# One 512-column matmul for high weights with high and low tokens, in a two-block transformer kernel on one core

## The chip, the cores and the metric

The kernel runs on one core of a Trainium2 chip. The metric is the device time in microseconds. Beside it stands one profiled execution, from which all rows below are taken.

## What is computed

Two transformer blocks one after the other on 256 tokens of width 2048, in float32. What matters here is that nearly all of the work is products of a token matrix with a weight matrix:

```python
h = rms_norm(x, mix_pre_g[l]);  proj = h @ w_in[l]              # 2048 x 7168
x = x + rms_norm(jnp.concatenate([o_da, o_hg], -1) @ w_out[l], mix_post_g[l])
qx = h @ w_cq[l];  kv = m @ w_ckv[l];  x = x + rms_norm(o @ w_co[l], cross_post_g[l])
gate, up = jnp.split(h @ w_ffn_in[l], 2, axis=-1)               # 2048 x 11264
x = x + rms_norm((jax.nn.silu(gate) * up) @ w_ffn_out[l], ffn_post_g[l])
```

The second block has its own input projection (w_in_2), two branches (w_branch_a_2, w_branch_b_2), w_out_2 and a feed-forward of the same size. Between the products stand a differential attention, two chunked linear recurrences (HGRN2 and gated linear attention), a cross attention and a pooling mixer.

## The kernel before, in words

**Split in high and low.** The products are made from numbers in the format fp32r. Each float32 weight tile in RAW is copied by ScalarE into RH (high, rounded to fp32r), and VectorE (for some tiles GpSimd) makes RL = RAW - RH (low). The tokens are split in the same way when they are normalised: AH and AL for one set, BH and BL for the other. A product is the sum of three: high by high, high by low and low by high.

**Slots.** The weights arrive in 961 slots of 512 KB (one of 128 KB). The SyncE queue issues one DMA per slot into one of NR = 3 buffers of RAW (L2036) as soon as the slot three before it has been made low. High and low tiles have NH = 4 buffers each; ScalarE and VectorE work LA = 3 slots ahead of TensorE (`upto`). TensorE waits for the low tile of a slot (`wait_low`), multiplies it, and counts it in s_slot. A slot of 512 columns holds two rows of 128 inputs.

**Groups.** A group is 512 output columns with all its inputs: 8 slots where the depth is 2048. A group's sums fill two PSUM banks, a unit. In the first mixer, the cross attention and the second mixer two units (4 banks) take turns, in the feed-forwards four (8 banks).

- by_feature (82 groups, 640 slots; output features on the partitions): the weights are the stationary operand, and 256 token columns stream. Each 128 x 128 piece of weights has three matmuls of 256 columns: low weights with high tokens, high weights with high tokens, high weights with low tokens.
- by_token (the rest, 320 slots; tokens on the partitions): tokens are stationary, and 512 weight columns stream, again three matmuls each.
- LR is a group of 16 columns in one slot, made like by_feature.

```python
mm(o, lo[:, j, cs], H[:, k, :], k == 0 and c % 2 == 0, False)
mm(o, hi[:, j, cs], H[:, k, :], False, False)
t = mm(o, hi[:, j, cs], L[:, k, :], False, end)
```

**Evictions.** Each engine's program is one list in a fixed order. At the last slot of a by_feature group VectorE waits for that slot, multiplies the two banks by the row scale RR in one operation of 1024 elements per partition (`rowed`), and counts s_free_v; only after that, in its program, does it make the low tile four slots on. Gates then go on to ScalarE (Silu, Sigmoid); in the feed-forward an up group is followed by the product with the gate on VectorE, a high copy on ScalarE and a low tile on VectorE.

**Side work.** The attention, the recurrences, the pooling and the row scales are generators (`Sides`) that are put between slots: `sides.behind(i)` runs what is due after slot i, and slot numbers are what each piece is due at. So a slot number sets the place of all side work on every engine.

**Norms.** At five places (ahead of the groups q0, cq, Fg0, K0, Hg0; the list NORMED) the whole of x is transposed by TensorE (L426), and high and low tokens are made from PSUM (norm). The first group behind a norm takes input k as soon as its low tokens are there (`ready`). The row scale comes later: `row_task` makes it while that group is multiplied, ScalarE copies it to RR after slot 6 of the group, and the eviction of the group waits for it (s_rr).

## Time and profile before

| | us |
|---|---|
| median of 3 runs | 2925.64 (2925.23 to 2925.99) |
| the profiled execution, its own time | 2927.0 |
| its span from first to last instruction | 2925.2 |
| busy: TensorE matmul | 2884.4 |
| busy: TensorE weight load | 2709.9 |
| busy: VectorE | 1626.3 |
| busy: ScalarE | 1314.6 |
| busy: GpSimd | 190.1 |

The profiled execution took 1.8 us more than its span, and 1.4 us more than the median of the runs. Matmuls are pipelined: the duration of one in the profile (some 0.28 us for 256 columns) is longer than its distance to the next, so a rate is read from starts, or from the chain of waits, which gives a stretch's length and its count of matmuls. "PEclk" and "clock" are the granted TensorE clock as a share of 2.4 GHz. The DMA share is that of 16 DMA engines. AR is a pool of working memory (activations, recurrences, evicted sums), SP and ST are small scratch tiles, and EYE is the identity of the transposes.

### The profile page before, as it was taken

The numbers are of one execution on the slowest core, as the hardware profiler recorded it, in microseconds if no ns is written. First come the engines' busy times: TensorE is split into PE (matmuls) and PEld (weight loads), VectorE is DVE, ScalarE is ACT, GpSimd is POOL, SyncE is SP. The second block draws the span as 40 slices with busy tenths as digits, with TensorE's granted clock in tenths as the row PEclk, the third lists the DMA queues.
The fourth block names the chain that finished last, engine by engine and source line by source line (L and its number), as shares of the span: only waits on it lengthen the run. The fifth ranks groups of instructions, "written<-read, shape, count | busy, mean of one in ns | idle before, by whom it ended". The sixth has DMA issues, their size and how long they took to land.

```text
span 2925.2 us, 46819 instructions
## 1 busy us (share of the span) xinstructions
PE 2884.4 (99%) x20372; PEld 2709.9 (93%) x20372; DVE 1626.3 (56%) x1682; ACT 1314.6 (45%) x1537; POOL 190.1 (6%) x109
## 2 busy tenths in 40 slices
PE   8999999999999999999999999999999999999998
PEld 8999898889989998998999988999889989998996
DVE  4667755565544554556557654555555544554555
ACT  5555444553444343345444544444454343434333
POOL 0023210110000000002221000000010000000001
PEclk9999999999999999999999999999999999999999
DMA  7554455456566656655555565665555656556654
GB/s 250 161 165 145 129 166 196 159 174 183 177 201 182 186 186 190 185 181 169 169 155 152 161 184 153 189 191 184 187 185 176 194 190 187 179 181 201 186 182 158
DMA packets 268285, 521.17 MB, mean 178 GB/s; under 512 B 18032, under 2 KB 18464, under 8 KB 267440
## 3 DMA queue, kind: packets, MB, share of 16 engines
q1 hardware_dynamic: 266464, 510.52, 56.4%
q0 software_dynamic: 1328, 7.42, 0.7%
q8 instruction: 160, 2.62, 0.4%
q14 instruction: 45, 0.37, 0.0%
q10 hardware_dynamic: 288, 0.24, 0.0%
HBM read 516.01 MB, written 2.11 MB: 177 GB/s over the span
## 4 chain that ended last, share of the span: by engine, by line
PE 96%; DVE 2%; issue 1%; ACT 0%; POOL 0%; DMA 0%; SPq 0%; DVEq 0%; ACTq 0%
PE PS L423 95%; DVE X L1316 1%; PE PS L426 1%; DVE AR L1310 1%; POOL ST L1895 0%; DMA X<-in_x 0%; ACT SP L886 0%; DVE RL L1310 0%; DVE AL L1316 0%; ACT RH L886 0%; POOL RL L1872 0%; DVE AR L1481 0%; DVE BL L1316 0%; ACT AR L886 0%; DVE ST L1313 0%
## 5 line engine op out<-in xcount | busy, mean ns | idle before, releaser
L1310 DVE TENSOR_TENSOR RL<-RAW,RH 128x1024 fp32r<-128x1024 f32 x917 | 1125.2, 1237 | 1131.5 <-ACT RH L886 1129.9
L886 ACT ACTIVATE RH<-RAW 128x1024 fp32r<-128x1024 f32 (+1 forms) x961 | 1008.9, 1059 | 1219.0 <-PE PS L423 965.4
L423 PE MATMUL PS<-AH,RL 128*128 128x256 f32 (+1 forms) x3280 | 937.0, 286 | 3.1 <-issue 2.1
L423 PE MATMUL PS<-AL,RH 128*128 128x256 f32 (+1 forms) x3280 | 929.5, 283 | 0.0
L423 PE MATMUL PS<-AH,RH 128*128 128x256 f32 (+1 forms) x3280 | 929.3, 283 | 0.0
L423 PEld LDWEIGHTS PS<-AH,RL 128*128 128x128 f32 (+1 forms) x3280 | 629.4, 192 | 7.1 <-issue 3.4
L423 PEld LDWEIGHTS PS<-AH,RH 128*128 128x128 f32 (+1 forms) x3280 | 629.4, 192 | 1.3 <-issue 0.7
L423 PEld LDWEIGHTS PS<-AL,RH 128*128 128x128 f32 (+1 forms) x3280 | 629.1, 192 | 0.3
L423 PE MATMUL PS<-BH,RL 128*128 128x256 f32 x1856 | 526.2, 284 | 0.5 <-DVE BL L1316 0.5
L423 PE MATMUL PS<-BL,RH 128*128 128x256 f32 x1856 | 525.2, 283 | 0.0
L423 PE MATMUL PS<-BH,RH 128*128 128x256 f32 x1856 | 525.2, 283 | 0.0
L423 PEld LDWEIGHTS PS<-BH,RL 128*128 128x128 f32 x1856 | 356.3, 192 | 0.9 <-DVE BL L1316 0.7
L423 PEld LDWEIGHTS PS<-BH,RH 128*128 128x128 f32 x1856 | 356.3, 192 | 0.1
L423 PEld LDWEIGHTS PS<-BL,RH 128*128 128x128 f32 x1856 | 356.3, 192 | 0.0
L423 PE MATMUL PS<-RH,AL 128*128 128x512 f32 x864 | 338.5, 392 | 0.0
L423 PE MATMUL PS<-RH,AH 128*128 128x512 f32 x864 | 336.8, 390 | 0.0
L423 PE MATMUL PS<-RL,AH 128*128 128x512 f32 x864 | 336.7, 390 | 0.0
L423 PEld LDWEIGHTS PS<-RH,AH 128*128 128x128 f32 x864 | 162.5, 188 | 34.1
L423 PEld LDWEIGHTS PS<-RL,AH 128*128 128x128 f32 x864 | 162.7, 188 | 33.5 <-issue 0.2
L423 PEld LDWEIGHTS PS<-RH,AL 128*128 128x128 f32 x864 | 162.7, 188 | 33.1 <-issue 0.2
L423 PE MATMUL PS<-RH,BL 128*128 128x512 f32 x416 | 162.3, 390 | 0.0
L423 PE MATMUL PS<-RL,BH 128*128 128x512 f32 x416 | 161.9, 389 | 0.0
(114 smaller groups left out, 1777.3 us busy)
## 6 DMA issues: line engine op xcount, KB each, us to landing
RAW<-in_w_in SPq DMA_DIRECT2D x288, 512.0 KB, 3.8
RAW<-in_w_ffn_in SPq DMA_DIRECT2D x176, 512.0 KB, 4.3
RAW<-in_w_ffn_out SPq DMA_DIRECT2D x88, 512.0 KB, 4.1
RAW<-in_w_ffn_gate SPq DMA_DIRECT2D x88, 512.0 KB, 4.0
RAW<-in_w_ffn_up SPq DMA_DIRECT2D x88, 512.0 KB, 4.2
RAW<-in_w_ffn_down SPq DMA_DIRECT2D x88, 512.0 KB, 4.0
RAW<-in_w_out SPq DMA_DIRECT2D x64, 512.0 KB, 4.3
RAW<-in_w_branch_b SPq DMA_DIRECT2D x32, 512.0 KB, 4.3
```

Of the source, the lines that this page charges most:

```text
L423: return g.matmul(o, l, r, start=start, stop=stop, skip_group_check=True)
L426: return g.transpose(o, i, ident)
L886: return g.activation(o, i, f, bias=bias, scale=scale, accum_out=accum)
L1310: return g.tensor_tensor(o, a, b, f)
L1316: return g.scalar_tensor_tensor(o, a, s, b, f0, f1)
```

## The change

High and low tokens of one input chunk now lie side by side (A_HL and B_HL, 512 columns), and in by_feature one matmul of 512 columns takes a piece of high weights with both; a second of 256 columns takes the low weights with the high tokens. The 512-column result needs a whole bank: its left half collects high by high and low by high, its right half high weights by low tokens. So a bank holds 128 output features where it held 256, and a by_feature group of 512 columns goes in two passes of 256 columns each, 4 slots per pass, with one unit per pass. Its slots are now four input rows by 256 columns, in place of two by 512: the same bytes, in runs of 1 KB in place of 2 KB.

The two halves have to be added. At the end of each pass ScalarE copies the right halves (512 elements per partition) into the place of the result and counts the new semaphore s_low_sum; VectorE adds the left halves from PSUM to it, waits for itself (`step`), and multiplies by RR: three operations of 512 elements per pass, six per group, where there was one of 1024. ckv0, which ScalarE evicted with one copy, goes the same way without the scale.

Behind a norm (NORMED) the first pass isn't evicted at its end but at the last slot of the second, since the row scale isn't there before. Slot numbers don't change, so the side work keeps its places. The transposes of the first mixer's attention output move from banks 2 and 3 to banks 4 and 5, and wait for the copy out of those (s_hoc) in place of g1's eviction. LR's three matmuls per input become two. by_token is as before.

```diff
-        AH, AL = sb("AH", [P, 16, T], F32R), sb("AL", [P, 16, T], F32R)
-        BH, BL = sb("BH", [P, 16, T], F32R), sb("BL", [P, 16, T], F32R)
+        A_HL, B_HL = sb("A_HL", [P, 16, 2, T], F32R), sb("B_HL", [P, 16, 2, T], F32R)
+        AH, AL = A_HL[:, :, 0, :], A_HL[:, :, 1, :]
+        BH, BL = B_HL[:, :, 0, :], B_HL[:, :, 1, :]
...
+        def two_parts(banks):
+            both = PS[:, banks[0]:banks[1] + 1, :]
+            return both[:, :, 0:T], both[:, :, T:2 * T]
+        def in_pass(ap, p):
+            return ap[:, 512 * p:512 * p + 512].rearrange("p (c t) -> p c t", t=T)
...
-        def group(name, w, k0, nk, c0, units, n=512):
+        def one_pass(name, w, k0, nk, c0, n, units):
             per = min(nk, 1024 // n)
             ids = []
             for k in range(k0, k0 + nk, per):
                 ids.append(len(slots))
                 slots.append((w[k * P:(k + per) * P, c0:c0 + n].rearrange("(k p) n -> p k n", p=P), per, n))
-            b = 2 * (len(groups) % units)
-            groups[name], unit[name] = ids, [b, b + 1]
+            if name in NORMED and name not in passes:
+                turns[0] = (turns[0] - 1) % 4 + 1 if units == 4 else turns[0] % 2
+            passes.setdefault(name, []).append(ids)
+            b = 2 * (turns[0] % units)
+            turns[0] = b // 2 + 1
+            unit[name, len(passes[name]) - 1] = [b, b + 1]
+        def by_columns(name, w, nk, c0, units):
+            for p in range(2):
+                one_pass(name, w, 0, nk, c0 + 256 * p, 256, units)
+        def by_tokens(name, w, k0, nk, c0, units):
+            one_pass(name, w, k0, nk, c0, 512, units)
...
+            if n[0] in "vi":
+                by_tokens(n, w_in, 0, 16, IN[n[:-1]] + 512 * int(n[-1]), 2)
+            else:
+                by_columns(n, w_in, 16, IN[n[:-1]] + 512 * int(n[-1]), 2)
...
-                    group(f"{tag}g{j}", wg, 0, 16, 512 * j, 4)
-                    group(f"{tag}u{j}", wu, 0, 16, 512 * j, 4)
+                    by_columns(f"{tag}g{j}", wg, 16, 512 * j, 4)
+                    by_columns(f"{tag}u{j}", wu, 16, 512 * j, 4)
                 for c in range(4):
-                    group(f"{tag}o{p}_{c}", wo, 4 * a, 4 * (b - a), 512 * c, 4)
+                    by_tokens(f"{tag}o{p}_{c}", wo, 4 * a, 4 * (b - a), 512 * c, 4)
...
+            for p in range(len(passes[n])):
+                free_of[n, p] = [(s_free_v, len(free_of) + 1)] * 2
+            read_v[n] = len(free_of)
+        for i, n in enumerate(by_scalar):
+            read_a[n] = i + 1
+            free_of[n, 0] = [(s_free_a, i + 1)] * 2
...
-            def by_feature(name, H, L, ready=None):
-                banks, k = unit[name], 0
-                wait_unit(name)
-                for i in groups[name]:
-                    wait_low(i)
-                    hi, lo = parts(i)
-                    per = slots[i][1]
-                    for j in range(per):
-                        if ready:
-                            g.wait_ge(*ready(k))
-                        end = i == last(name) and j == per - 1
-                        for c in range(4):
-                            o = PS[:, banks[c // 2], (c % 2) * T:(c % 2) * T + T]
-                            cs = slice(c * P, c * P + P)
-                            mm(o, lo[:, j, cs], H[:, k, :], k == 0 and c % 2 == 0, False)
-                            mm(o, hi[:, j, cs], H[:, k, :], False, False)
-                            t = mm(o, hi[:, j, cs], L[:, k, :], False, end)
-                        k += 1
-                        if j == 0:
-                            sides.behind(i - 0.5)
-                    t.then_inc(s_slot, 1)
-                    sides.behind(i)
+            def by_feature(name, HL, ready=None):
+                for p, ids in enumerate(passes[name]):
+                    banks, k = unit[name, p], 0
+                    wait_unit(name, p)
+                    for i in ids:
+                        wait_low(i)
+                        hi, lo = parts(i)
+                        for j in range(4):
+                            if ready and p == 0:
+                                g.wait_ge(*ready(k))
+                            end = i == ids[-1] and j == 3
+                            for c in range(2):
+                                cs = slice(c * P, c * P + P)
+                                mm(PS[:, banks[c], :], hi[:, j, cs], HL[:, k, :, :].rearrange("p h t -> p (h t)"),
+                                   k == 0, False)
+                                t = mm(PS[:, banks[c], 0:T], lo[:, j, cs], HL[:, k, 0, :], False, end)
+                            k += 1
+                            if j == 1:
+                                sides.behind(i - 0.5)
+                        t.then_inc(s_slot, 1)
+                        sides.behind(i)
...
-                    b = 2 + i % 2
+                    b = 4 + i % 2
                     g.wait_ge(s_hn_v, 8)
                     if i < 2:
-                        g.wait_ge(s_free_v, read_v["g1"])
+                        g.wait_ge(s_hoc, 2)
...
-            by_token("wo0", AH, AL, lambda k: (s_mxl, max(4, k // 2 + 1)))
+            by_token("wo0", AH, AL, lambda k: (s_mxl, k // 2 + 1))
...
-            def through(name, evict=None):
-                for i in groups[name]:
-                    upto(i + LA)
-                    if slots[i][1] == 2:
-                        sides.behind(i - 0.5)
-                    if evict and i == last(name):
-                        g.wait_ge(s_slot, i + 1)
-                        evict(unit[name])
-                    sides.behind(i)
+            def through(name, evict=None, home=None, guard=()):
+                for p, ids in enumerate(passes[name]):
+                    for i in ids:
+                        upto(i + LA)
+                        if slots[i][2] > 16:
+                            sides.behind(i - 0.5)
+                        if i == ids[-1]:
+                            g.wait_ge(s_slot, i + 1)
+                            if home is not None:
+                                for s, v in guard:
+                                    g.wait_ge(s, v)
+                                act(in_pass(home, p), two_parts(unit[name, p])[1]).then_inc(s_low_sum, 1)
+                        if evict and i == last(name):
+                            evict(unit[name, 0])
+                        sides.behind(i)
...
+                        through(f"{tag}g{j}", gate, SG[j % 2], [(s_hlo, count + j - 1)] if j > 1 else ())
+            through("k0", None, U(1)[:, 0:1024])
...
             def through(name, evict=None):
-                for i in groups[name]:
-                    upto(i + LA)
-                    if slots[i][1] == 2:
-                        sides.behind(i - 0.5)
-                    if evict and i == last(name):
-                        g.wait_ge(s_slot, i + 1)
-                        evict(unit[name])
-                    sides.behind(i)
+                for p, ids in enumerate(passes[name]):
+                    for i in ids:
+                        upto(i + LA)
+                        if slots[i][2] > 16:
+                            sides.behind(i - 0.5)
+                        if name in NORMED and i == last(name):
+                            g.wait_ge(s_slot, passes[name][0][-1] + 1)
+                            evict(unit[name, 0], 0, low_sum[name, 0])
+                        if evict and i == ids[-1] and (p or name not in NORMED):
+                            g.wait_ge(s_slot, i + 1)
+                            evict(unit[name, p], p, low_sum.get((name, p)))
+                        sides.behind(i)
...
-                def evict(banks):
-                    src = flat(banks).rearrange("p (c t) -> p c t", t=T)
-                    to = o.rearrange("p (c t) -> p c t", t=T)
-                    r = RR[:, 0:1, :].broadcast_to([P, 4, T])
+                def evict(banks, p, count):
+                    high = two_parts(banks)[0]
+                    to, r = in_pass(o, p), RR[:, 0:1, :].broadcast_to([P, 2, T])
+                    g.wait_ge(s_low_sum, count)
+                    step(tt(to, high, to, ALU.add))
                     g.wait_ge(s_rr, n + 1)
                     if k is None:
-                        t = tt(to, src, r, ALU.mult)
+                        t = tt(to, to, r, ALU.mult)
                     else:
-                        t = stt(to, src, k, r, ALU.mult, ALU.mult)
+                        t = stt(to, to, k, r, ALU.mult, ALU.mult)
```

On TensorE, at the start of group q0 (EYE and X: the transposes of x; AH, AL, A_HL: tokens; RH, RL: weights). Before:

```order
L426 MATMUL PS<-EYE,X 128x128 [waits x_loaded_3]
L426 MATMUL PS<-EYE,X 128x128
L423 MATMUL PS<-AH,RL 128x256 [waits norm_low_made,low_made_by_vector]
L423 MATMUL PS<-AH,RH 128x256
L423 MATMUL PS<-AL,RH 128x256
```

and now, the first two pieces of 128 features of the first input chunk, and the first of the second:

```order
L463 MATMUL PS<-EYE,X 128x128
L460 MATMUL PS<-A_HL,RH 128x512 [waits norm_low_made,low_made_by_vector]
L460 MATMUL PS<-A_HL,RL 128x256
L460 MATMUL PS<-A_HL,RH 128x512
L460 MATMUL PS<-A_HL,RL 128x256
L460 MATMUL PS<-A_HL,RH 128x512 [waits norm_low_made]
```

Three matmuls per piece of weights have become two, and the wait for the next input chunk comes after two pieces, not four.

On VectorE, around the last slot of group q0 (RL: low tiles of the slots ahead; ST: the row statistics; AR<-PS,RR: the eviction of all 512 columns). Before:

```order
L1310 TENSOR_TENSOR RL<-RAW,RH 128x1024 [waits high_made] x6
L1319 TENSOR_REDUCE ST<-ST 128x2 [waits row_squared]
L1313 TENSOR_SCALAR ST<-ST 128x2 [waits vector_step]
L1310 TENSOR_TENSOR RL<-RAW,RH 128x1024 [waits high_made] x3
L1316 SCALAR_TENSOR_TENSOR AR<-PS,RR 128x1024 [waits row_scale_ready,slot_multiplied]
```

and now:

```order
L1366 TENSOR_TENSOR RL<-RAW,RH 128x1024 [waits high_made] x6
L1375 TENSOR_REDUCE ST<-ST 128x2 [waits row_squared]
L1369 TENSOR_SCALAR ST<-ST 128x2 [waits vector_step]
L1366 TENSOR_TENSOR RL<-RAW,RH 128x1024 [waits high_made] x3
L1366 TENSOR_TENSOR AR<-PS,AR 128x512 [waits low_sum_copied,slot_multiplied]
L1372 SCALAR_TENSOR_TENSOR AR<-AR,RR 128x512 [waits row_scale_ready,vector_step]
L1366 TENSOR_TENSOR AR<-PS,AR 128x512 [waits low_sum_copied,slot_multiplied]
L1372 SCALAR_TENSOR_TENSOR AR<-AR,RR 128x512 [waits row_scale_ready,vector_step]
```

Both passes of q0 are evicted behind the low tile three slots on, one after the other, with two operations each.

## Rows read from the trace of the kernel before

**Rows 1.** The page, parts 1 and 4: busy time; the chain by engine.

```profile
PE 2884.4 (99%) x20372; PEld 2709.9 (93%) x20372; DVE 1626.3 (56%) x1682; ACT 1314.6 (45%) x1537; POOL 190.1 (6%) x109
...
PE 96%; DVE 2%; issue 1%; ACT 0%; POOL 0%; DMA 0%; SPq 0%; DVEq 0%; ACTq 0%
```

**Rows 2.** Chain of waits: start, length, what; row-scale transposes and feature groups.

```profile
37.45 0.22 PE PS L426 x2
...
1888.27 5.76 PE PS L423 x48
```

**Rows 3.** ScalarE's timeline in a stretch of by_token slots, first and tenth high tile.

```profile
1099.98 1.06 ACT L886 ACTIVATE RH<-RAW 128x1024 fp32r<-128x1024 f32 x1 [1.66 <-PE PS L423]
...
1124.46 1.06 ACT L886 ACTIVATE RH<-RAW 128x1024 fp32r<-128x1024 f32 x1 [1.66 <-PE PS L423]
```

**Rows 4.** TensorE's timeline, LR: 16-column weights, first and ninth shown.

```profile
1399.80 0.28 PE L423 MATMUL PS<-AH,RL 128*16 128x256 f32 x1
...
1400.70 0.28 PE L423 MATMUL PS<-AL,RH 128*16 128x256 f32 x1
```

**Rows 5.** TensorE's timeline behind the fourth norm: lower clock, and its end.

```profile
1371.00 0.41 PE L423 MATMUL PS<-AH,RL 128*128 128x256 f32 x1
1371.21 0.41 PE L423 MATMUL PS<-AH,RH 128*128 128x256 f32 x1
...
1374.54 0.28 PE L423 MATMUL PS<-AL,RH 128*128 128x256 f32 x1
1374.65 0.28 PE L423 MATMUL PS<-AH,RL 128*128 128x256 f32 x1
```

**Rows 6.** Groups of instructions by shape: evictions and their nearest kin.

```profile
L1310 DVE TENSOR_TENSOR AR<-PS,RR 128x1024 f32<-128x1024 f32 x68 | 83.2, 1224 | 42.0 <-PE PS L423 41.9
L1310 DVE TENSOR_TENSOR AR<-PS,AR 128x512 f32<-128x512 f32 x48 | 32.5, 687 | 16.5 <-PE PS L423 9.1 <-ACT SP L886 7.1
L886 ACT ACTIVATE AR<-PS 128x512 f32<-128x512 f32 x12 | 7.1, 597 | 14.5 <-PE PS L423 13.8 <-PE PS L426 0.7
```

**Rows 7.** VectorE's timeline, one operation of 512 elements, SBUF to SBUF.

```profile
263.53 0.67 DVE L1310 TENSOR_TENSOR AR<-AR 128x512 f32<-128x512 f32 x1
```

**Rows 8.** VectorE's timeline: the eviction of a feed-forward gate group.

```profile
729.48 1.23 DVE L1310 TENSOR_TENSOR AR<-PS,RR 128x1024 f32<-128x1024 f32 x1 [0.50 <-PE PS L423]
```

**Rows 9.** Windows in the first mixer: busy (count) per engine, granted clock, DMA.

```profile
262.00:270.00 8.00, 8.00 (x69) 8.00 (x68) 7.92 (x11) 7.28 (x7) 3.16 (x2) 1.00 0.49 138
270.00:280.00 10.00, 6.51 (x53) 6.40 (x53) 10.00 (x10) 5.66 (x6) 2.92 (x1) 0.94 0.38 114
...
290.00:300.00 10.00, 10.00 (x45) 8.26 (x45) 9.97 (x14) 7.93 (x8) 3.85 (x2) 1.00 0.53 158
300.00:310.00 10.00, 7.67 (x49) 6.43 (x47) 10.00 (x14) 2.11 (x2) 2.35 (x1) 0.97 0.53 146
```

**Rows 10.** The SyncE queue's timeline over that stretch.

```profile
255.41 54.76 SPq L2036 DMA_DIRECT2D RAW<-in_w_in  x15
```

**Rows 11.** VectorE's timeline in the fourth norm: low tokens of the 16 chunks.

```profile
1368.46 6.40 DVE L1316 SCALAR_TENSOR_TENSOR AL<-PS,GC,AH 128x256 fp32r<-128x256 f32 x16
```

**Rows 12.** DMA queues, 640 to 760 us: packets, MB, share of 16 engines.

```profile
q1 hardware_dynamic: 10964, 21.13, 59.0%
```

**Rows 13.** The same, 2 to 8 us; q10 carries the two small loads of ScalarE.

```profile
q1 hardware_dynamic: 787, 1.45, 80.3%
q10 hardware_dynamic: 288, 0.24, 15.3%
```

**Rows 14.** Weight DMAs: time to landing, all slots.

```profile
DMA to landing us min/median/max: 3.0/4.1/9.5
```

**Rows 15.** The window 30 to 60 us, columns as in rows 9.

```profile
30.00:60.00 30.00, 30.00 (x247) 29.22 (x246) 17.07 (x26) 14.92 (x19) 1.67 (x3) 1.00 0.85 282
```

**Rows 16.** ScalarE's timeline in that window: a high tile that waits for its load.

```profile
44.69 1.06 ACT L886 ACTIVATE RH<-RAW 128x1024 fp32r<-128x1024 f32 x1 [5.15 <-DMA RAW<-in_w_in]
```

**Rows 17.** A window over most of the second feed-forward, columns as in rows 9.

```profile
2200.00:2860.00 660.00, 660.00 (x4774) 628.07 (x4773) 338.32 (x280) 268.17 (x258) 0.00 (x0) 1.00 0.61 186
```

More of the change, by code:

```diff
@@ L180, in build @@
         ffn_groups("H", A["w_ffn_gate_2"][0], A["w_ffn_up_2"][0], A["w_ffn_down_2"][0])
+        groups = {n: [i for ids in passes[n] for i in ids] for n in passes}
         def first(name):
@@ L471, in by_token @@
             def by_token(name, H, L, ready=None):
-                banks, k = unit[name], 0
+                banks, k = unit[name, 0], 0
                 wait_unit(name)
@@ L493, in by_token_halves @@
             def by_token_halves(name, H, L):
-                banks, ids = unit[name], groups[name]
+                banks, ids = unit[name, 0], groups[name]
                 head, tail = ids[:-3], ids[-3:]
@@ L1200, in scalar @@
             norm(0, AH, 0)
-            for n in ("q0", "k0"):
-                through(n)
+            through("q0", None, U(0)[:, 0:1024])
+            through("k0", None, U(1)[:, 0:1024])
             def v_home(j):
@@ L1209, in scalar @@
             through("v0", v_home(0))
[L1210 to L1211 removed]
+            through("q1", None, U(0)[:, 1024:2048])
+            through("k1", None, U(1)[:, 1024:2048])
             through("v1", v_home(1))
[L1213 to L1214 removed]
+            for j in range(2):
+                through(f"f{j}", None, KK[:, 1024 * j:1024 * j + 1024])
+                through(f"qh{j}", None, QH[:, 1024 * j:1024 * j + 1024])
             def i_home(j):
@@ L1251, in scalar, with low_rank @@
             norm(3, AH, last("Fo2_3") + 1)
-            for n in ("K0", "LR", "K1", "Q0", "Q1", "P0", "P1"):
-                through(n)
+            through("K0", None, U(1)[:, 0:1024])
+            def low_rank(banks):
+                act(GL, PS[0:16, banks[0], T:2 * T]).then_inc(s_low_sum, 1)
+            through("LR", low_rank)
+            through("K1", None, U(1)[:, 1024:2048])
+            for j in range(2):
+                through(f"Q{j}", None, U(0)[:, 1024 * j:1024 * j + 1024])
+            for j in range(2):
+                through(f"P{j}", None, PP[:, 1024 * j:1024 * j + 1024])
             def sigmoids(G, j, base):
@@ L1713, in tokens, with evict @@
                 for c in range(3):
-                    def evict(banks):
+                    def evict(banks, p, low):
                         g.wait_ge(s_gb, (16, 32, 64)[i])
@@ L1725, in half @@
                     if b == 0:
-                        gain(0, 3, unit[f"{name}3"])
+                        gain(0, 3, unit[f"{name}3", 0])
                         g.wait_ge(s_tmul, 8 * i + 7)
@@ L1729, in half @@
                     if b:
-                        gain(1, 3, unit[f"{name}3"])
+                        gain(1, 3, unit[f"{name}3", 0])
                     post_add(n, b)
@@ L1770, in half @@
                         def half(k):
-                            add(k, unit[f"{tag}o2_3"])
+                            add(k, unit[f"{tag}o2_3", 0])
                             g.wait_ge(s_fsq, 8 * f + 7 + k)
@@ L1795, in vector, with keys @@
                 through(f"g{j}", rowed(GT[:, 1024 * j:1024 * j + 1024], 0))
-            through("ckv0")
+            def keys(banks, p, low):
+                g.wait_ge(s_low_sum, low)
+                tt(in_pass(KT, p), two_parts(banks)[0], in_pass(KT, p), ALU.add).then_inc(s_free_v, 1)
+            through("ckv0", keys)
             tokens(0, 0, 1)
```

247 lines of the change are left out of this document (129 added, 118 removed).

## The prediction

> **What bounds the kernel now.** I read the page first. TensorE's matmuls are busy for 2884.4 of 2925.2 us, and the chain of waits is 96% TensorE; VectorE is at 56%, ScalarE at 45% [rows 1]. So TensorE's stream sets the time, and the question is what one matmul costs in it. The durations don't tell, since matmuls overlap; the chain of waits does: in a stretch of feature groups 48 matmuls of 256 columns take 5.76 us, 0.120 us each [rows 2]. At the full clock 2.4 GHz 256 columns are 0.1067 us, so 13.3 ns come on top. For 512 columns I take the by_token slots: ScalarE makes one high tile per slot there, nine slots lie between 1099.98 and 1124.46 us [rows 3], 2.72 us per slot of 12 matmuls, 0.2267 us each. 512 columns are 0.2133 us; again 13.3 ns on top. So what a matmul costs beyond its columns is the same at both lengths, and a kernel that streams the same columns in fewer matmuls saves it. Two rows bound it. With weights of 16 columns eight matmuls take 0.90 us, 0.1125 each, 5.8 ns on top [rows 4]: part of the 13.3 ns belongs to the 128-column weights. Behind a norm, at a lower granted clock, starts are 0.21 us apart [rows 5], which is 256 columns at 1.2 GHz with nothing on top.
>
> **The change part by part.**
>
> *Matmuls removed.* 640 feature slots have 8 pieces of weights each, 5120 pieces. One costs 3 x 0.120 = 0.360 us now. After, it is one matmul of 512 and one of 256 columns; the trace never shows them alternating. From below it is bounded by both at the 5.8 ns of rows 4: 0.2133 + 0.1067 + 0.0116 = 0.332 us; from above by no gain, 0.360 us, the load of the short matmul's turn eating what is saved. I take the sum of the two rates seen, 0.2267 + 0.120 = 0.3467, since rows 2 and 3 have the same weights, types and bank traffic. Columns don't change. Gain 5120 x 0.0133 = 68.3 us. Where the clock is low there is nothing to gain: until about 1374.5 us, some 4 us behind this norm [rows 5] and, I take it, behind each of the 5, about 65 pieces, 0.9 us. Left: **-67.4 us**. LR saves 16 x 5.8 ns, nothing.
>
> The Trainium skill (TensorE: Matmul & The Clock Gate, Back-to-back issue gap) gives a warm gap of N/2.4 + 2.5 ns, so 2.5 ns on top where rows 2 and 3 have 13.3; by it the gain would be 5120 x 2.5 = 12.8 us. I go by the rows.
>
> *Evictions.* Per group VectorE had one operation of 1.22 us; ScalarE now has two copies of 0.60 us, and VectorE two additions of 0.69 [rows 6] and two multiplications, which I price at 0.67 by an operation of that size in SBUF [rows 7]. VectorE: 2 x 1.36 - 1.22 = +1.5 us per group, ScalarE +1.2. Over 82 groups that is +123 and +98 us: 61% and 49% busy, no new bound as averages. What hides them is the lead of three slots: 3 x 2.77 = 8.3 us. At the end of a gate group the eviction starts as soon as TensorE is through [rows 8]. The worst place is the end of an up group: copy 0.60, add and multiply 1.36, product with the gate 1.22, high copy 1.06, then the low tile of the hidden values 1.22 and the weights' low tile 1.24, with 0.4 for hand-overs 7.1 us behind the slot's end. TensorE needs that tile at 8.3. It is hidden, with 1.2 us to spare (before: 6.2 of 8.64). If the cover goes, each of the 22 up groups costs what is over. A unit's eviction is never late by itself: VectorE evicts slot i before it makes the low tile of i+4, and TensorE wants the unit again at i+5.
>
> *Where VectorE is already the bound.* Around 262 to 310 us VectorE is at 97 to 100% in most windows, and TensorE idles 3.5 and 2.3 us [rows 9]. There the faster matmuls give nothing: 15 slots are issued in 55 us [rows 10], 13 in this stretch, 13 x 0.107 = 1.4 us of the gain lost; and two groups' evictions lengthen it by 2 x 1.5. **+4.4 us**.
>
> *Behind a norm.* Pass 0 is evicted only at the group's last slot. With two units (q0, cq, K0) the next pass needs its banks right behind that slot. From the end of slot 6: high tile 1.06, low tile 1.23, addition and multiplication 1.36, hand-overs 0.3: 3.95 us, against a slot of 2.77 and the row scale's transposes, 0.2 [rows 2]. **+1.0 us, three times: +2.9**. With four units the banks aren't wanted. The first pass reads its 16 input chunks in half the time, but the norm makes a chunk in 0.4 us [rows 11], and the pass takes 0.69: no wait.
>
> *Loads.* A slot is 512 runs of 1 KB in place of 256 of 2 KB. Now a packet takes 0.590 x 16 x 120 us / 10964 = 103 ns [rows 12], small ones included; so 256 x 103 / 16 = 1.65 us of 2.88 per slot. The nearest rows for shorter packets are the start: 288 packets of 833 bytes at 0.153 x 16 x 6 / 288 = 51 ns beside 787 of 1842 bytes at 98 [rows 13]. The line between gives 60 ns at 1 KB: 1.92 us of 2.77 per slot. Bounds: 51.5 (half of 103) and 103 ns. The loads stay hidden: landing takes 4.1 us [rows 14], and a buffer comes round every 8.3 us, of which high and low tile take 2.4, so 5.8 us of landing are allowed. The exception is the start, where the DMA share is 0.85 [rows 15] and a high tile waits 5.15 us for its load [rows 16]; heavier loads there may reach TensorE: I take **+2 us**, between 0 and 6.
>
> The Trainium skill (DMA: Bandwidth & Descriptors, Specifications) asks for transfers of 512 B or more for line rate. By that the 1 KB runs cost no more in total than the 2 KB ones, and the +2 would be 0.
>
> *Moved banks, changed waits.* The attention output's transposes now wait for a copy that is made before, beside the g groups, wo0 for the same low tiles as before, and the branch mix goes in halves with the same sum: nothing, since TensorE's idle time at those places is 0 now; if the copy were late, a slot's wait would show there.
>
> **Sum:** -67.4 + 4.4 + 2.9 + 2.0 = -58.1 us. The profiled execution's span would be 2867.1 and its own time 2868.9. It ran 1.4 us above the median, so on the median 2925.64 - 58.1 = **2867.5 us**.
>
> **The rivals.**
>
> A. *Shorter pair.* The fixed part comes from loading weights behind a short matmul, and under 512 columns it hides: 0.332 us or even 0.330. 5120 x 0.028 = 143 us less the 9.3 given back: about 2792 us. Against: the by_token stream is all 512 columns and still has 13.3 ns.
>
> B. *The lead is eaten.* Late landings (the maximum is 9.5 us [rows 14]) meet up groups with 1.2 us to spare. Place: low tiles of slots 4 on behind an up group. At 1 us for each of 22, +22 us: 2889.5. For it: VectorE's chain there. Against: TensorE is busy throughout the feed-forward now [rows 17].
>
> C. *The loads become the bound.* One mechanism: if a packet has a price of its own and 1 KB costs the same 103 ns, a feature slot takes 512 x 103 / 16 = 3.30 us of all DMA engines, more than TensorE's 2.77. 640 x 0.53 = +337 us: 3205 us. It decides from 2.77 x 16 / 512 = 86.6 ns per packet on. Against it speak rows 13.
>
> D. *Only the part of rows 4 goes.* If the rest of the 13.3 ns is paid by the array for the columns or the weights in either order, each piece saves 5.8 ns: 29.7 - 9.3 = -20.4, 2905.2 us. By the gap of 2.5 ns in the Trainium skill (same section as above) it would be 12.8 - 9.3, no change at 2922.
>
> E. *The change doesn't save what it says.* In alternation a pair costs 0.360, and the added work remains: +9.3, 2934.9 us.
>
> **How the numbers follow.** A difference under 0.2% (5.9 us) can't be told from none. Chances: the forecast 0.70 (it spans 2857, all of the 68.3 kept, to 2881, with 14 more us given back), A 0.05, B 0.12, C 0.05, D 0.05, E 0.03. Faster: 0.70 + A + B + 0.03 of D = 0.90. Same: 0.02 of D and 0.01 of E = 0.03. Slower: C and 0.02 of E = 0.07. The range takes the forecast and B and leaves the rest out: 2850 (1.5 ns less per matmul pair than taken) to 2893.
>
> **What would show it.** Right: in a feature stretch the chain has 16 matmuls (one slot) in 2.77 us; TensorE's matmul count falls by 5136; its idle time grows only around 262 to 310 us and by about 1 us behind q0, cq and K0; DMA share near 0.7 in the feed-forwards, landing under 5 us; VectorE near 61%. Wrong: a slot at 2.66 or 2.88 us (A, E); TensorE waiting for low tiles behind up groups (B); a DMA share near 1 with ScalarE waiting for RAW at every slot (C).

## The result, and the profile after

| | us |
|---|---|
| kernel before, median of 9 runs beside it | 2925.99 (2925.23 to 2928.15) |
| changed kernel, median of 9 runs | 2912.66 (2910.27 to 2920.77) |
| ratio, 95% interval | 0.9957 (0.9946 to 0.9967): faster by 0.43% |
| its profiled execution: time, span, granted clock | 2912.26, 2910.4, 0.993 |
| forecast, range | 2867.5, 2850 to 2893 |

The sign came as forecast, the size did not: 13 us less instead of 58, outside the range. The page after, parts 1, 3 and 4, beside [rows 1]:

```profile
PE 2847.8 (98%) x15236; PEld 2431.7 (84%) x15236; DVE 1753.1 (60%) x1936; ACT 1397.6 (48%) x1705; POOL 194.7 (7%) x109
...
q1 hardware_dynamic: 430304, 510.52, 56.6%
...
PE 89%; DVE 5%; DMA 2%; ACT 2%; issue 1%; POOL 0%; SPq 0%; DVEq 0%; ACTq 0%
```

5136 matmuls are gone and VectorE is at 60%, both as said. But the chain has lost 7 points of TensorE to VectorE, DMA and ScalarE, and TensorE's idle time has grown from 40.8 to 62.6 us (span less busy time). Which waits, in the order of time lost (all waits of TensorE, after; what, us, times, longest):

```profile
PE PS L463 <- DVE X L1372: 12.8, 14, 2.5
PE PS L460 <- DVE AR L1366: 11.4, 5, 7.3
PE PS L463 <- DMA X<-in_x: 7.5, 2, 6.7
PE PS L460 <- issue: 7.4, 3, 2.9
PE PS L460 <- DVE AR L1372: 4.6, 2, 2.8
PE PS L460 <- ACT SP L923: 3.2, 4, 2.0
```

The same view of before gave 12.2 us for X, 6.8 for the load of x, 4.1 for DVE AR, 3.9 for issue and no row for SP. What has grown most is the waiting for tiles that VectorE makes beside the weights (both DVE AR rows, 7.3 + 4.6); with issue and ScalarE's SP (3.5 + 3.2) it is some 19 us.

To see where, the traces are cut at the first transpose of each norm; the last stage ends where the last matmul of its products starts. The third and fourth columns belong to two experiments below:

| stage, us | before | after | unfused | passes_only |
|---|---|---|---|---|
| first mixer | 514.3 | 524.3 | 529.9 | 518.9 |
| cross attention | 86.1 | 89.0 | 88.5 | 87.1 |
| first feed-forward | 754.5 | 744.5 | 754.5 | 754.5 |
| second mixer | 799.2 | 788.6 | 802.7 | 802.4 |
| second feed-forward | 753.9 | 745.2 | 753.9 | 753.9 |

The first mixer and the cross attention became slower. The feed-forwards, where TensorE hardly waits, gained 10.0 and 8.7 us where 1408 pieces of 13.3 ns should give 18.8 each. So two things are off: the price of a pair of matmuls, and the price of the passes.

**The pair.** The chain of waits of the changed kernel is one piece of TensorE in both stretches shown here (start, length, what); the first lies in part 1 of the first feed-forward, the second in part 2:

```profile
699.91 60.09 PE PS L460 x347
...
899.89 60.30 PE PS L460 x341
```

The same code takes 6 matmuls fewer in 60 us. TensorE's timeline in the two (start, length, instruction):

```profile
699.75 0.28 PE L460 MATMUL PS<-A_HL,RL 128*128 128x256 f32 x1
699.87 0.39 PE L460 MATMUL PS<-A_HL,RH 128*128 128x512 f32 x1
...
701.13 0.28 PE L460 MATMUL PS<-A_HL,RL 128*128 128x256 f32 x1
...
909.62 0.40 PE L460 MATMUL PS<-A_HL,RH 128*128 128x512 f32 x1
...
911.04 0.40 PE L460 MATMUL PS<-A_HL,RH 128*128 128x512 f32 x1
```

Four pairs from 699.75 to 701.13 are 0.345 each, four from 909.62 to 911.04 are 0.355. Over whole slots of 8 pairs the numbers are 2.77 us (0.3467 a pair, as forecast) and 2.83 us (0.3533). The granted clock is 1.00 in both. Of the 511 slots that nothing interrupts and that show either value (within 0.02 us), 137 took 2.77 and 374 took 2.83. The states last long: all of part 1 in the first feed-forward is at 2.77, parts 2 and 3 and the whole second feed-forward are at 2.83. In the kernel before such a slot took 2.88.

**The passes.** VectorE in the first mixer, beside the f and qh groups, side work and eviction in one queue:

```profile
212.69 1.22 DVE L1366 TENSOR_TENSOR RL<-RAW,RH 128x1024 fp32r<-128x1024 f32 x1
215.26 0.69 DVE L1366 TENSOR_TENSOR AR<-PS,AR 128x512 f32<-128x512 f32 x1 [1.35 <-ACT AR L923]
215.99 0.69 DVE L1366 TENSOR_TENSOR AR<-AR,RR 128x512 f32<-128x512 f32 x1
216.60 0.42 DVE L1523 COPY AR<-PS 128x256 f32<-128x256 f32 x1
216.94 3.13 DVE L1369 TENSOR_SCALAR AR<-AR,ST 128x256 f32<-128x256 f32 x4
```

VectorE stands idle for 1.35 us until ScalarE has copied the right half, then adds and multiplies, and only then turns to the heads' tiles, which TensorE needs for its side matmuls. (The last line, four operations in 3.13 us, holds a second loss; see experiment 12.) The other place is behind K0. VectorE there, with the two operations of pass 0, of pass 1 and the low tile of a later slot:

```profile
1397.06 0.68 DVE L1366 TENSOR_TENSOR AR<-PS,AR 128x512 f32<-128x512 f32 x1
1398.75 2.60 DVE L1366 TENSOR_TENSOR AR<-AR,RR 128x512 f32<-128x512 f32 x1 [1.01 <-ACT RR L923]
1401.28 0.68 DVE L1366 TENSOR_TENSOR AR<-PS,AR 128x512 f32<-128x512 f32 x1
```

Pass 0 is released by the multiplication. That waits 1.01 us for the row scale, and then it takes 2.60 us where its kin take 0.69. GpSimd makes a low tile in the same time (its timeline there):

```profile
1398.46 2.35 POOL L1947 TENSOR_TENSOR RL<-RAW,RH 128x1024 fp32r<-128x1024 f32 x1 [3.97 <-ACT RH L923]
```

LR wants the banks of pass 0. In the window 1350 to 1420 us this is a wait of TensorE:

```profile
PE PS L460 <- DVE AR L1366: 3.2, 1, 3.2
```

**The loads** behaved. In the window 640 to 760 us (queue, packets, MB, share of 16 engines), and over all slots:

```profile
q1 hardware_dynamic: 23384, 23.21, 63.2%
```

```profile
DMA to landing us min/median/max: 2.9/4.5/10.1
```

A packet of 1 KB takes 0.632 x 16 x 120 / 23384 = 51.9 ns where one of 2 KB took 103 [rows 12]: price by bytes, the lower bound of the forecast. The Trainium skill (DMA: Bandwidth & Descriptors, Specifications) gives 512 B as the least transfer for line rate; the trace agrees, with half the time for half the bytes.

### The profile page after: what moved, and what is told of

Read it like the earlier page. It is cut to its first block, busy times and chain, and to the rows that moved or that the text cites. A ratio compares the mean times of both kernels' runs of the same rounds, so it can differ in the third digit from the quotient of the medians.

```text
span 2910.4 us, 37252 instructions
## 1 busy us (share of the span) xinstructions
PE 2847.8 (98%) x15236; PEld 2431.7 (84%) x15236; DVE 1753.1 (60%) x1936; ACT 1397.6 (48%) x1705; POOL 194.7 (7%) x109
## 4 chain that ended last, share of the span: by engine, by line
PE 89%; DVE 5%; DMA 2%; ACT 2%; issue 1%; POOL 0%; SPq 0%; DVEq 0%; ACTq 0%
PE PS L460 88%; DVE RL L1366 1%; DVE AR L1366 1%; DMA RAW<-in_w_in 1%; DVE X L1372 1%; ACT RH L923 1%; DMA RAW<-in_w_ffn_out 1%; DMA RAW<-in_w_ffn_down 1%; PE PS L463 1%; ACT SP L923 1%; DVE A_HL L1372 0%; ACT AR L923 0%; POOL ST L1970 0%; DVE AR L1369 0%; POOL RL L1947 0%
## 5 line engine op out<-in xcount | busy, mean ns | idle before, releaser
L460 PE MATMUL PS<-A_HL,RH 128*128 128x512 f32 (+1 forms) x3280 | 1165.5, 399 | 8.7 <-DVE AR L1366 3.2
L460 PE MATMUL PS<-A_HL,RL 128*128 128x256 f32 (+1 forms) x3280 | 920.7, 281 | 0.0
L460 PEld LDWEIGHTS PS<-A_HL,RH 128*128 128x128 f32 (+1 forms) x3280 | 616.4, 188 | 159.0 <-issue 4.7
L460 PE MATMUL PS<-B_HL,RH 128*128 128x512 f32 x1856 | 656.6, 399 | 0.5 <-DVE B_HL L1372 0.5
L460 PEld LDWEIGHTS PS<-A_HL,RL 128*128 128x128 f32 (+1 forms) x3280 | 620.2, 189 | 1.4 <-issue 0.7
L460 PE MATMUL PS<-RH,A_HL 128*128 128x512 f32 x1728 | 539.1, 391 | 0.1
L460 PE MATMUL PS<-B_HL,RL 128*128 128x256 f32 x1856 | 520.8, 281 | 0.0
L460 PEld LDWEIGHTS PS<-B_HL,RH 128*128 128x128 f32 x1856 | 348.7, 188 | 87.1 <-DVE B_HL L1372 0.7
L460 PEld LDWEIGHTS PS<-B_HL,RL 128*128 128x128 f32 x1856 | 350.5, 189 | 0.1
L460 PE MATMUL PS<-RL,A_HL 128*128 128x512 f32 x864 | 336.7, 390 | 0.0
```

The lines of the kernel that those rows point to most:

```text
L460: return g.matmul(o, l, r, start=start, stop=stop, skip_group_check=True)
```

## The experiments

Each ran beside the kernel before on its own chip: that took 2927.12 us (unfused, mixer1_whole, lo_first, grouped), 2927.32 (passes_only, crossed, normed_whole, mixer1_whole_grouped), 2927.05 (mirrored, again, extra_matmul) and 2926.5 (k1_low_by_vector). Ratios are to that.

**1. unfused.** Only the wide matmul is taken back:

```diff
-mm(PS[:, banks[c], :], hi[:, j, cs], HL[:, k, :, :].rearrange("p h t -> p (h t)"), k == 0, False)
+mm(PS[:, banks[c], 0:T], hi[:, j, cs], HL[:, k, 0, :], k == 0, False)
+mm(PS[:, banks[c], T:2 * T], hi[:, j, cs], HL[:, k, 1, :], False, False)
 t = mm(PS[:, banks[c], 0:T], lo[:, j, cs], HL[:, k, 0, :], False, end)
```

> Everything of the change but the wide matmul: two passes, 1 KB runs, copy of the right half, add and multiply stay; high weights x high tokens and high weights x low tokens are two matmuls of 256 columns again. Theory 1 (the missing 45 us are half stalls that the passes' evictions make at the unit turnovers of the first mixer and behind the normed groups, half a pair that costs 0.353 us in some stretches): slots go back to 2.88 us, the stalls of the first mixer stay (they do not depend on the wide matmul), so 2950 to 2968 us, 25 to 42 above the kernel before. Theory 2 (the stalls come from the faster TensorE outrunning loads and their halves): with TensorE at its old pace they vanish, so 2924 to 2935 us.

2945.71 us, ratio 1.0069 (1.0057 to 1.0082): in neither range, nearer to that of theory 1. The stages (table above) tell more than the total. In the feed-forwards passes, short runs, copies and additions cost nothing at all, 754.5 and 753.9 as before. The first mixer pays 15.6 us, the cross attention 2.4 and the second mixer 3.5. So theory 2 falls, since TensorE has its old pace here and the losses stay. As for theory 1, 21.5 us of losses stay where it expected 25 to 42. The wide matmul by itself is worth 33 us (2945.71 to 2912.66), half of what 68.3 promised.

**2. passes_only.** As unfused, but all three matmuls add into the left half, so copy and addition go:

```diff
-mm(PS[:, banks[c], T:2 * T], hi[:, j, cs], HL[:, k, 1, :], False, False)
+mm(PS[:, banks[c], 0:T], hi[:, j, cs], HL[:, k, 1, :], False, False)
...
-g.wait_ge(s_low_sum, count)
-step(tt(to, high, to, ALU.add))
 g.wait_ge(s_rr, n + 1)
-t = tt(to, to, r, ALU.mult)
+t = tt(to, high, r, ALU.mult)
```

> Three matmuls of 256 columns, all three into the left half of the bank (as before), in two passes with 1 KB runs; no right half, so no copy of it and no add: one multiply per pass. (LR alone keeps its wide matmul.) The variant with copy and add, unfused, took 2946 us, 19 above the kernel before. Theory E (the copy on ScalarE and the second VectorE operation per pass lengthen every eviction, and side work waits behind them): most of the 19 us go, 2928 to 2933. Theory T (a unit comes round twice as often, and 1 KB runs): most stay, 2940 to 2946.

2936.06 us, 1.0032 (1.002 to 1.0043), in neither range. Both theories hold half: 9.7 us go with copy and addition, 8.7 stay with the passes and the 1 KB runs, which no run here separates. By stages copy and addition cost 11.0 us in the first mixer and 1.4 in the cross attention; passes and runs cost 4.6 us in the first mixer, 1.0 in the cross attention and 3.2 in the second mixer. TensorE's side matmuls in the window 100 to 535 us, with the idle time before them, of the changed kernel, of passes_only and of the kernel before:

```profile
L460 PE MATMUL PS<-AR 128*128 128x64 f32 (+3 forms) x360 | 48.5, 301 | 13.1 <-DVE AR L1366 8.2 <-issue 4.6 <-DVE B_HL L1372 0.3
```

```profile
L460 PE MATMUL PS<-AR 128*128 128x64 f32 (+3 forms) x360 | 47.7, 298 | 8.9 <-DVE AR L1361 5.7 <-issue 3.2
```

```profile
L423 PE MATMUL PS<-AR 128*128 128x64 f32 (+3 forms) x360 | 47.6, 298 | 5.8 <-DVE AR L1310 4.1 <-issue 1.8
```

The wait for VectorE's side tiles grows with each operation that an eviction puts into its queue.

Waiting is not all of it. The first mixer as one window, of the kernel before, of passes_only and of unfused (columns as in [rows 9]):

```profile
5.46:519.74 514.28, 505.00 (x3444) 467.33 (x3445) 325.75 (x437) 257.86 (x347) 74.92 (x35) 0.99 0.55 172
5.79:524.71 518.92, 505.12 (x3445) 466.59 (x3445) 329.44 (x449) 256.51 (x346) 74.82 (x35) 0.99 0.55 170
5.52:535.38 529.86, 510.15 (x3445) 470.34 (x3446) 342.43 (x469) 267.43 (x368) 75.59 (x35) 0.97 0.54 167
```

TensorE idles 9.3, 13.8 and 19.7 us. So the 4.6 us of passes_only are idle time. Of the 11.0 us from there to unfused 5.9 are idle time, and 5.1 are busy time, for the same number of matmuls. The granted clock accounts for these: it is at 1.2 GHz for 13.7, 13.7 and 27.3 us of the three. Another 13.7 us at half the clock cost up to 6.8 us of TensorE's work, by estimate. One of the additional low stretches of unfused begins at 379.6 us, behind a wait of TensorE of 2.9 us that ends at 377.7; the granted clock of the window 370 to 390 us is 0.91.

**3. mixer1_whole.** The names in this list keep one pass of 512 columns, three matmuls of 256 and one multiplication (ckv0 its copy):

```diff
+WHOLE = ["q0", "k0", "q1", "k1", "f0", "qh0", "f1", "qh1", "g0", "g1", "ckv0", "cq", "K0"]
 def by_columns(name, w, nk, c0, units):
+    if name in WHOLE:
+        one_pass(name, w, 0, nk, c0, 512, units)
+        return
```

> The first mixer's eleven feature groups, cq and K0 are as in the kernel before (one pass of 512 columns, three matmuls of 256, one multiply per group); both FFNs and the rest of the second mixer keep the change. Stage accounting of the two traces: the first mixer took 10.0 us more with the change, the cross stage 2.9, K0 with its turnover 3 to 5. Theory 1 (these losses are the passes' evictions in stages with two units): they go, and the rest keeps its gain of about 30, so 2894 to 2899 us. Rival (the time lost there is paid elsewhere, since side work is only shifted, or the state of the stream in the FFNs changes with it): 2905 to 2915.

2895.75 us, 0.9892 (0.9879 to 0.9906), as theory 1 had it. The first mixer takes 515.0 us, the cross attention 86.1, as before the change, and TensorE no longer waits behind K0. Undoing 13 of the 82 changed groups makes the kernel 17 us faster than the change.

**4. lo_first**, **5. grouped**, **6. crossed** and **7. mirrored** change the order of matmuls alone (in crossed TensorE also waits for two input chunks at a time behind a norm). Per 128 rows of weights, with banks a and b:

```text
change     512a 256a 512b 256b
lo_first   256a 512a 256b 512b
grouped    512a 512b 256a 256b
mirrored   512a 256a 256b 512b
crossed    512a 256b 512a' 256b' 512b 256a 512b' 256a'   (' is the next 128 rows)
```

> In each pair the 256 columns of the low weights come first and the 512 of the high weights second; nothing else. Theory P (the pair's price of 0.3467 or 0.3533 us is a matter of where the stream falls against some tick, and it keeps its state until something breaks the stream): both prices still appear, in other stretches perhaps, time 2900 to 2925. Theory O (the order of the two sizes inside a bank sets the price in part): all slots go to one value; all 2.77 us gives about 2892, all 2.83 about 2925.

> Per 128 rows of weights the order is 512, 512, 256, 256 (banks a, b, a, b) where it was 512, 256, 512, 256 (a, a, b, b). Theory P (phase of the stream): two prices remain, a pair 0.3467 or 0.3533, total 2900 to 2925. Theory B (the low-weight matmul must wait for the wide one before it in the same bank, 7 ns in the slow stretches): with the other bank between them all slots take 2.77 us, total about 2892.

> Sizes still alternate (512, 256, 512, 256), but the 256 columns go to the other bank than the 512 before them: over two k the banks run a, b, a, b, b, a, b, a. Theory B (a matmul pays up to 7 ns more where it adds into the bank that the one before it has just written): 6 of 8 steps are free of it, slots near 2.77 us in the FFNs, total 2898 to 2903. Theory Z (what costs is the alternation of sizes, 512 to 256, whatever the bank): two prices as in the change, 2907 to 2917.

> Per 128 rows of weights the order is 512, 256, 256, 512 with banks a, a, b, b: every second step keeps its size, and three of four size changes of the change are now two of four, all of them inside one bank. Theory Z (the alternation of 512 and 256 is what lets a pair cost 0.3533 us, the bank has no part in it): one price, 0.3467, FFN feature parts of 488 us each, total 2897 to 2902, as grouped had it. Theory B2 (it takes a change of size inside the same bank): two prices remain, 2906 to 2915.

| | median us | ratio (95%) | part 2 of the feed-forwards, us (64 slots) |
|---|---|---|---|
| before | 2927 | 1 | 184.3, 184.3 |
| change | 2912.66 | 0.9957 | 180.9, 180.9 |
| lo_first | 2908.88 | 0.9944 (0.9931 to 0.9958) | 180.9, 180.9 |
| crossed | 2911.73 | 0.995 (0.9937 to 0.9962) | 180.9, 180.9 |
| grouped | 2899.2 | 0.9905 (0.9891 to 0.9918) | 178.3, 178.3 |
| mirrored | 2899.52 | 0.9909 (0.9893 to 0.9926) | 178.3, 178.3 |

Theory O falls: lo_first has both prices. Theory B looked right after grouped, and crossed refuted it: the 256 columns go to the other bank there, and slots of 2.83 us remain, all 168 in the first feed-forward. Theory Z stands: mirrored changes sizes inside one bank but keeps the size at every second step, and behaves as grouped does. Windows of 900 to 1060 us (us, then busy and count per engine) of the change, crossed, grouped and mirrored:

```profile
900.00:1060.00 160.00, 160.00 (x907) 138.84 (x906) 94.65 (x91) 72.49 (x77) 0.00 (x0) 1.00 0.60 184
```

```profile
900.00:1060.00 160.00, 160.00 (x908) 138.66 (x907) 93.65 (x90) 72.25 (x77) 0.00 (x0) 1.00 0.61 187
```

```profile
900.00:1060.00 160.00, 160.00 (x921) 139.62 (x920) 95.13 (x92) 73.94 (x78) 0.00 (x0) 1.00 0.61 189
```

```profile
900.00:1060.00 160.00, 160.00 (x920) 139.57 (x919) 95.36 (x92) 73.89 (x79) 0.00 (x0) 1.00 0.62 188
```

907 and 908 matmuls against 921 and 920. Strictly alternating sizes have two prices, 0.3467 and 0.3533 us a pair; with equal sizes next to each other there is one, 178.3 / 512 = 0.3482, a little above the 0.3467 that was expected.

**8. again** is the changed kernel once more; **9. extra_matmul** adds one or two matmuls ahead of four groups:

```diff
+EXTRA = {"Fg4": [64], "Fg8": [128], "Hg4": [256], "Hg8": [64, 64]}
...
+for w in EXTRA.get(name, ()):
+    mm(PS[:, banks[0], 0:w], hi[:, 0, 0:P], HL[:, 0, 0, 0:w], True, False)
```

> The changed kernel once more, to see whether slots of 2.77 and 2.83 us fall into the same stretches in another execution. Theory P: the parts behind a token stage (parts 2 and 3 of both FFNs) are at 2.83 again, those behind waits (the first parts, the second mixer) may differ. Theory S: all stretches as in the first profile.

> The order of the change; ahead of the first feature group of FFN parts 2 and 3 stand one or two small matmuls more, written over by the next: 64 columns (first FFN, part 2), 128 (part 3), 256 (second FFN, part 2), twice 64 (part 3). In the change these four parts all ran at 2.83 us a slot. Theory P (the stream stays in the state in which it came out of the stage before): at least one of the four parts runs at 2.77. Theory S (the state belongs to the stage: its loads, evictions or buffers): all four stay at 2.83.

One run each, 2914.73 and 2908.54 us. In again the first part of the first feed-forward runs at 2.83 and that of the second at 2.77, the other way round than in the first profile; parts 2 and 3 are at 2.83 again. In extra_matmul the last part, behind two matmuls of 64 columns, runs at 2.77, and the other three stay at 2.83. The window 2705 to 2825 us of the change and of extra_matmul:

```profile
2705.00:2825.00 120.00, 120.00 (x681) 104.02 (x680) 70.50 (x69) 54.94 (x59) 0.00 (x0) 1.00 0.60 186
```

```profile
2705.00:2825.00 120.00, 120.00 (x694) 104.95 (x693) 71.02 (x69) 56.14 (x60) 0.00 (x0) 1.00 0.61 187
```

So theory P stands and S falls: the price is a state of the stream, not of the stage. The same instructions run at either, from execution to execution. Not at random, though: in the six profiles with alternating sizes and no added matmul (the change, again, lo_first, crossed, mixer1_whole, k1_low_by_vector) all 24 second and third parts, which stand behind by_token slots, run at 2.83, while of the 12 first parts, behind a norm, 5 run at 2.77. Against these 24 the one of four that ran at 2.77 behind two added matmuls is hardly chance, but it is a single case, and why one matmul of 64, 128 or 256 columns did nothing isn't shown. The two states also fit the wide spread of the change's runs, 10.5 us over 9, against 2.9 over 4 for grouped.

**10. normed_whole** has grouped's order and keeps q0, cq and K0 in one pass.

> The order 512, 512, 256, 256, and q0, cq and K0 alone in one pass as before. Theory N (a good part of the first mixer's and the cross stage's loss is the group behind a normed one, that has to wait for an eviction that cannot begin before the row scale): q0, cq and K0 each give back about 3 us: 2888 to 2892. Theory S (the first mixer loses by the evictions of all its groups, beside its side work): cq and K0 give back 2.5 and 3.5, q0 next to nothing: 2892 to 2896.

2888.98 us, 0.9869 (0.9855 to 0.9882), 10.2 less than grouped: theory N. By stages against grouped the first mixer gives back 3.0, the cross attention 2.4 and the second mixer 4.8.

**11. mixer1_whole_grouped** has both edits.

> Both edits at once: the first mixer's feature groups, cq and K0 as in the kernel before, everywhere else the order 512, 512, 256, 256. Theory: the two losses are separate, so the stages add up from the profiles: 515 and 86 from mixer1_whole, 740.6 and 738.1 from grouped for the two FFNs, some 781.5 for the second mixer, 16 less than mixer1_whole: 2877 to 2884 us. Rival (the two overlap: once TensorE is quicker in the FFNs the loads are what it waits for): 2888 to 2895.

2878.63 us, 0.9836 (0.9823 to 0.985): 49 us below the kernel before beside it and 34 below the change. The parts add up as expected. Its waits of TensorE on side tiles are those of before:

```profile
PE PS L464 <- issue: 4.4, 2, 2.7
PE PS L464 <- DVE AR L1399: 4.3, 2, 3.8
```

**12. k1_low_by_vector** moves the low tiles of three slots from GpSimd to VectorE in the changed kernel:

```diff
+on_pool -= set(groups["K1"][0:3])
```

> The change, but VectorE and not GpSimd makes the low tiles of K1's first three slots. Behind K0 in the changed kernel VectorE's multiplication of pass 0 (two inputs in SBUF, 128x512) took 2.60 us where its kin take 0.69, and GpSimd made a low tile from 1398.46 to 1400.81 us meanwhile. Theory G (VectorE's operation with two SBUF inputs is held up while GpSimd works in SBUF): it takes 0.69; VectorE has 1.23 us more ahead of it, so the wait of LR for its banks goes from 3.2 to about 2.8 us, and the time stays in 2909 to 2917. Rival (it is long for another reason, such as the row scale arriving late): it still takes 2.6, and the wait grows to some 4.8 us.

One run, 2913.49 us: no measurable effect on the total, as expected. But VectorE behind K0 now has one more low tile ahead and multiplies at its usual pace, and LR waits less:

```profile
1401.53 1.23 DVE L1367 TENSOR_TENSOR RL<-RAW,RH 128x1024 fp32r<-128x1024 f32 x1 [1.30 <-ACT RH L924]
1402.67 0.68 DVE L1367 TENSOR_TENSOR AR<-PS,AR 128x512 f32<-128x512 f32 x1
1403.39 0.69 DVE L1367 TENSOR_TENSOR AR<-AR,RR 128x512 f32<-128x512 f32 x1
```

```profile
PE PS L461 <- DVE AR L1367: 1.8, 1, 1.8
```

Theory G, with 1.8 us where 2.8 was expected: the 1.01 us of waiting for the row scale are gone too, since the additional low tile fills them. The Trainium skill (GPSIMD Engine Reference, Specifications) says that GpSimd's way into SBUF is shared with VectorE and contended by VectorE's instructions with two SBUF inputs. The trace agrees: in passes_only the same multiplication reads PSUM, and two of them take 1.29 us beside a low tile of GpSimd.

Among the multiplications by the row scale this is a single case (137 of them take 0.705 us in the mean). But other side work of VectorE meets GpSimd in the first mixer, in the kernel before too. The same four operations on the heads' tiles there, and GpSimd's next low tile; then GpSimd's low tile beside the 3.13 us shown above for the change:

```profile
209.91 1.38 DVE L1313 TENSOR_SCALAR AR<-AR,ST 128x256 f32<-128x256 f32 x4
211.86 2.41 POOL L1872 TENSOR_TENSOR RL<-RAW,RH 128x1024 fp32r<-128x1024 f32 x1 [6.71 <-ACT RH L886]
```

```profile
216.19 2.74 POOL L1947 TENSOR_TENSOR RL<-RAW,RH 128x1024 fp32r<-128x1024 f32 x1 [6.79 <-ACT RH L923]
```

In the change the eviction has pushed the four operations into GpSimd's low tile, and they take 1.75 us more. Over the first mixer, operations of VectorE beside such low tiles that are over 0.3 us longer than the median of their kind are 12 in the kernel before, 17.8 us too long in sum, 12 (16.9) in passes_only, 13 (19.9) in unfused and 14 (22.6) in the change. So copy and addition cost VectorE some 3 us of this, and the faster TensorE as much again. How much of it reaches TensorE isn't shown.

## Why the prediction was wrong

The sum on the span was -58.1, the traces give 2910.4 - 2925.2 = -14.8. Of the 43 us between them:

- *Matmuls removed, the term of -67.4.* Mis-sized: this is the step that failed most. "I take the sum of the two rates seen, 0.2267 + 0.120" holds in one of two states; in the other, in which most slots ran, a pair costs 0.3533 us. From unfused to the change the stages give 10.0 and 8.7 us in the feed-forwards, 14.1 in the second mixer and 5.6 in the first, none in the cross attention (0.5 more). The feature stretches of both feed-forwards went from 1014.5 to 992.8 us, 21.7 less where 2816 pieces make 37.5. The stretches of the second mixer give 14.0 of 20.5, and the first mixer and the cross attention 5.1 of 10.2. Together 40.8 of 67.4 came: **26.6 us** are missing. The 374 slots at 2.83 make 20 of them (374 x 8 x 0.0067); the rest lies in slots that side work, waits or a low clock interrupt, and isn't divided further. That 0.3467 was the price and not a bound was the mistake; no row of before alternated sizes, and the likeliest case's own range kept only 14 us for everything.
- *Evictions, VectorE-bound stretch and Behind a norm, with Loads: 4.4 + 2.9 + 2.0.* Mis-sized: unfused minus before is 15.6 + 2.4 + 3.5 = 21.5 us, **12 more**. TensorE's idle time in the stages grew by 14.6 us of these, from 24.2 to 38.8; the other 6.9 are busy time, and the granted clock is at 1.2 GHz for 37.5 us in place of 20.5, which would cost up to 8.5 us by estimate. For that the prediction had no term: it counted a low clock only as pieces that gain nothing. "A unit's eviction is never late by itself" was right in the feed-forwards, but in the first mixer what is late is the side work queued behind the eviction on VectorE, all along 100 to 535 us and not only from 262 to 310. Behind K0 the chain left out the wait for ScalarE's copy of the row scale, 1.01 us, and the 1.9 by which GpSimd held up the multiplication: 3.2 us of waiting instead of 1.0. The 2.0 for loads at the start did not come: from 5 to 100 us TensorE waits for no weight load and no low tile, in unfused or in the change, only 1.1 and 1.8 us for q0's eviction.
- The first norm began 1.2 us later (the load of x took longer), the last token part of the first feed-forward took 67.8 us instead of 65.3, and that of the second 0.5 more: **4 us**, not forecast. In unfused and in mixer1_whole the 65.3 are back, and in again the first takes 67.4 and the second 65.3; why, no run tells.

One small term was also read wrongly: 4 us at 0.21 us a matmul are 6 pieces, so five norms make some 30 pieces and not 65, and in the kernel before the clock is low behind the first and fourth norm alone (1.00 in the windows 519 to 535, 605 to 622 and 2159 to 2176 us). It is worth less than 1 us.

Of the rivals, B (the lead is eaten behind up groups) did not happen: the feed-forwards of unfused are as long as before to 0.1 us. C did not, with a packet at 51.9 ns against the 86.6 at which it decides. A and E did not happen: both prices lie between 0.332 and 0.360. D came nearest. Its pair costs 0.360 - 0.0058 = 0.3542 us, 0.0009 above that of the slower state, and with its total, 2905.2, it missed by 7.5 us where the forecast missed by 45. Its reason does not hold: the same instructions also run at 0.3467, and grouped, with the same columns and weights, at 0.3482. The total lies between D and E, since the added work cost 21.5 us and not the 9.3 that all of them give it. The gap of 2.5 ns that the Trainium skill (TensorE: Matmul & The Clock Gate, Back-to-back issue gap) gives for an isolated matmul would, by estimate, have the wide matmul save 12.8 us; measured are 33 in the order of the change and 46.5 in grouped (2945.71 to 2899.2). Here the measurement decides.

What was said of idle time was wrong in place and size; what was said of the matmul count, VectorE's share and the landing (4.5 us, under 5) was right; the DMA share in the feed-forwards was 0.59 to 0.63, not 0.7.

## What to carry to other kernels

A rate measured in a stream of equal matmuls is not the rate in a stream that mixes sizes: where lengths alternate, put equal ones side by side and measure. Work added to an eviction is free where the engine only evicts, and dear where side work that the critical engine needs waits in the same queue, the more so if the waits lower its granted clock; make such a change stage by stage, and leave out the groups whose eviction hangs on something late, such as a row scale.

## What the runs showed of the hardware

Alternating matmuls of 512 and 256 columns, fp32r with 128 x 128 weights at a granted clock of 1.00, run at 0.3467 or at 0.3533 us a pair, for over 100 us in one state; both states were seen in three of the orders tried, with either size first and with the 256 columns in the same or the other bank. Where every second matmul has the size of the one before it, a pair takes 0.3482. What sets the state stays open.

An operation of VectorE with two inputs in SBUF (128 x 512) took 2.60 us beside a low tile of GpSimd (2.35 us) and 0.69 without it; with one input in PSUM it took 0.69 beside one.
